# RWKV loop in another slot order with paired evictions, output stage in two overlapped passes

## What was changed

The loop keeps its 27 blocks of matmuls and its 48 transposes per chunk, in another order. Eight PSUM banks become four pairs; the two blocks of a squaring lie in one pair and are evicted by one instruction of 128x1024 (ScalarE for the squarings, VectorE with a joint mask for the two attention-like pairs). Buffers that were three deep are two deep. VectorE writes the bfloat16 state itself, and GpSimd takes the first inverse term (R0) and the decay of the float32 state. The block for y is computed with its operands exchanged, so that y comes out with features on the partitions and the output stage's 176 transposes per group go. The output stage works in two passes, where the second tile's centring overlaps the first tile's scaling, and the first tile's projection overlaps the second tile's scaling. The broadcasts by the indicator take two bfloat16 matmuls (high and low part) in place of one float32 matmul, in the output stage and in the front, where a ScalarE copy and a VectorE subtraction make the two parts. In the output stage GpSimd adds z1 and z2. Calls through small helpers are written out, which renames lines only.

```diff
-    m_su = sb("m_su", [128, 64], BF16)
-    m_il = sb("m_il", [128, 64], BF16)
-    m_sl = sb("m_sl", [128, 64], BF16)
-    m_id = sb("m_id", [128, 64], BF16)
+    msk = sb("msk", [128, 4, 64], BF16)
+    m_su, m_sl, m_il, m_id = (msk[:, i, :] for i in range(4))
     ind = sb("ind", [128, 8, 16], BF16)
-    indT = sb("indT", [16, 8, 128], F32)
+    indT = sb("indT", [16, 8, 128], BF16)
     Sst = sb("Sst", [128, 8, 64], F32)
-    Sbf = sb("Sbf", [128, 8, 64], BF16)
+    Sbf = sb("Sbf", [128, 2, 8, 64], BF16)
...
-    ps = [st.enter_context(nc.psum_tensor("ps%d" % i, [128, 512], F32)) for i in range(8)]
-    psb = [p[:].bitcast(BF16) for p in ps]
+    pp = [st.enter_context(nc.psum_tensor("pp%d" % i, [128, 1024], F32)) for i in range(4)]
+    ps = [pp[i // 2][:, i % 2 * 512:(i % 2 + 1) * 512] for i in range(8)]
+    psb = [p.bitcast(BF16) for p in ps]
...
+    lkb = (lp2(OB, 0), lp2(OB, 2))
+    lV = (lt(OB, 4), lt(OB, 5))
+    lNN = (lp2(OB, 6), lp2(OB, 8))
+    lMM = {1: (lp2(OB, 10),) * 2, 2: (lp2(OB, 12),) * 2, 3: (lp2(OB, 14), lp2(OB, 16)), 4: (lp2(OB, 18),) * 2}
+    lM5 = lt(OB, 20)
+    lAak = (lt(OB, 21), lt(o2, 0))
+    lArr = (lp2(o2, 2), lp2(o2, 4))
+    lR = ((lt(OA, 0), lt(OA, 1)), (lt(OA, 2),) * 2, (lt(OA, 3),) * 2, (lt(OA, 4), lt(OA, 5)), (lt(OA, 6), lt(OA, 7)), (lt(OA, 8),) * 2)
+    lW, lU = lt(OA, 9), lt(OA, 10)
...
+            def p_NN(c):
+                C = C0 + c
+                if c >= 1:
+                    w.wait_ge(*at("ld.arr", C - 1))
+                if c >= 2:
+                    w.wait_ge(*at("la.W", C - 2))
+                blk(2, [(ch(btT, c), ch(atT, c))])
+                blk(3, [(ch(atT, c), ch(btT, c))]).then_inc(*sig("lq.NN", C))
...
+            def square(mm, b):
+                blk(b, [(mm[:, 1], mm[:, 0])])
+                return blk(b + 1, [(mm[:, 0], mm[:, 1])])
+
+            def p_M1(c):
+                C = C0 + c
+                if c >= 1:
+                    w.wait_ge(*at("ld.R3", C - 1))
+                    w.wait_ge(*at("la.kb", C - 1))
+                w.wait_ge(*at("ld.NN", C))
+                square(lNN[C % 2], 0).then_inc(*sig("lq.M1", C))
...
+                blk(3, [(ch(atT, c), Sbf[:, (C - 1) % 2]), (lAak[C % 2], lV[C % 2])]).then_inc(*sig("lq.W", C))
...
+                a = lArr[C % 2]
+                blk(3, [(Sbf[:, (C - 1) % 2], ch(rtT, c)), (lU, a[:, 0]), (lV[C % 2], a[:, 1])]).then_inc(*sig("lq.Y", C))
...
             for s in range(13):
                 A, B, Z = s < 11, 1 <= s < 12, s >= 2
                 if A:
-                    p_kb(s)
-                    p_N(s)
-                    p_NT(s)
-                if Z:
-                    p_W(s - 2)
+                    p_NN(s)
                 if B:
-                    p_M(s - 1, 3)
-                    p_MT(s - 1, 3)
-                if A:
-                    p_aak(s)
-                    p_arb(s)
-                if Z:
-                    p_U(s - 2)
-                if B:
-                    p_R(s - 1, 3)
-                if A:
-                    p_M(s, 1)
-                    p_MT(s, 1)
+                    p_M4(s - 1)
                 if Z:
                     p_S(s - 2)
+                if A:
+                    p_M1(s)
                 if B:
-                    p_M(s - 1, 4)
-                    p_MT(s - 1, 4)
+                    p_R4(s - 1)
+                    p_M5(s - 1)
                 if Z:
                     p_Y(s - 2)
                 if A:
-                    p_R(s, 1)
-                    p_ark(s)
+                    p_R1(s)
+                    p_M2(s)
                 if B:
-                    p_R(s - 1, 4)
+                    p_aak(s - 1)
                 if A:
-                    p_M(s, 2)
-                    p_MT(s, 2)
+                    p_arr(s)
+                    p_v(s)
+                    p_M3(s)
                 if B:
-                    p_MT(s - 1, 5)
+                    p_R5(s - 1)
                 if A:
-                    p_v(s)
-                    p_R(s, 2)
+                    p_R2(s)
                 if B:
-                    p_R(s - 1, 5)
-
-        def out_a(g, t, hf):
-            c0, n = TT[t]
-
-            def tr(o):
+                    p_W(s - 1)
+                if A:
+                    p_kb(s)
+                    p_R3(s)
+                if B:
+                    p_U(s - 1)
+
...
+            def bcast_A(t, o):
+                n = TT[t][1]
                 if o >= 1:
-                    w.wait_ge(*at("uza.u_yc", g, t, o - 1))
+                    w.wait_ge(*at("ud.z1", g, t, o - 1))
                 elif t == 1:
-                    w.wait_ge(*at("uza.u_yc", g, 0, 7))
-                mm(ps[2][:, 0:n], cen[:], yTb[:, o % 2, 0:n]).then_inc(*sig("u_c", g, t, o))
-                if oi > 0:
-                    u_sum(g, t, o - 1)
-            u_sum(g, t, 4 * hf + 3)
-
-        def u_sum(g, t, o):
-            n = TT[t][1]
-            w.wait_ge(*at("uza.u_sq", g, t, o))
-            if o == 4:
-                w.wait_ge(*at("ula.u_rs", g, t, 0))
-            if o == 0 and t == 1:
-                w.wait_ge(*at("ula.u_rs", g, 0, 1))
-            mm(ps[3][0:8, 0:n], ind[:, o % 4, 0:8], ysq[:, o % 2, 0:n], o % 4 == 0, o % 4 == 3).then_inc(*sig("u_s", g, t, o))
-
-        def out_b(g, t, hf):
-            c0, n = TT[t]
-            w.wait_ge(*at("ula.u_rs", g, t, hf))
-            for oi in range(4):
-                o = 4 * hf + oi
-                if o >= 2:
-                    w.wait_ge(*at("uzd.u_z1", g, t, o - 2))
+                    w.wait_ge(*at("ud.z1", g, 0, 7))
+                w.wait_ge(*at("ud.lo", g, t))
+                e.matmul(ps[3][:, 0:n], indT[0:16, o, :], uh[0:16, 0:n], True, False)
+                e.matmul(ps[3][:, 0:n], indT[0:16, o, :], ul[0:16, 0:n], False, True).then_inc(*sig("uq.A", g, t, o))
...
+            w.wait_ge(*at("la.Y", 11 * g + 10))
+            w.wait_ge(*at("ld.Sb", 11 * g + 10))
+            w.wait_ge(*at("lp.Sf", 11 * g + 10))
+            w.wait_ge(*at("ld.s16l", g))
+            for o in range(8):
+                cen_mm(0, o)
+                if o >= 1:
+                    y_sum(0, o - 1)
+            y_sum(0, 7)
+            for o in range(8):
+                bcast_A(0, o)
+                cen_mm(1, o)
+                bcast_B(0, o)
+                if o >= 1:
+                    gate(0, o - 1)
+                    y_sum(1, o - 1)
+            gate(0, 7)
+            y_sum(1, 7)
...
+            for o in range(8):
+                bcast_A(1, o)
+                oproj(0, o)
+                bcast_B(1, o)
+                if o >= 1:
+                    gate(1, o - 1)
+                if o >= 2:
+                    norm3(0, o - 2)
...
+            gate(1, 7)
+            for o in range(8):
+                oproj(1, o)
                 if o < 2:
-                    w.wait_ge(*at("uzd.u_z1", g, t, 6 + o))
+                    norm3(0, 6 + o)
                 else:
-                    w.wait_ge(*at("o_res", g, i - 2))
-                for k in range(8):
-                    w.wait_ge(*at("uzd.u_z", g, t, k))
-                    m = mm(ps[b][:, 0:n], wt[:, k, (o % 4) * 128:(o % 4) * 128 + 128], rtT[t][:, k, 0:n], k == 0, k == 7)
-                m.then_inc(*sig("o_mm", g, i))
-                if o == 1:
-                    w.wait_ge(*at("uzd.u_z2", g, t, 7)) if t == 0 else w.wait_ge(*at("uzd.u_z", g, 1, 7))
-                if o >= 1:
-                    nrm(3, g, t, o - 1, *n3(g, t))
-            nrm(3, g, t, 7, *n3(g, t))
...
-        def out(g):
-            out_a(g, 0, 0)
-            out_b(g, 0, 0)
-            out_a(g, 0, 1)
-            out_b(g, 0, 1)
-            if g == 1:
-                samples_out()
-                w.wait_ge(*at("dvm.z_res"))
-                w.wait_ge(*at("acm.z_f"))
-            out_a(g, 1, 0)
-            oproj(g, 0)
-            out_b(g, 1, 0)
-            out_a(g, 1, 1)
-            out_b(g, 1, 1)
-            oproj(g, 1)
+                    norm3(1, o - 2)
+            norm3(1, 6)
+            norm3(1, 7)
...
+                w.on(e.activation(lMM[1][C % 2], pp[0][:].rearrange("p (a k n) -> p a k n", a=2, k=8), AF.Copy)).then_inc(*sig("la.M1", C))
...
+                w.on(e.tensor_tensor(lNN[C % 2], pp[1][:].rearrange("p (a k n) -> p a k n", a=2, k=8),
+                                     msk[:, 0:2, :].unsqueeze(2).to_broadcast([128, 2, 8, 64]), ALU.mult)).then_inc(*sig("ld.NN", C))
...
+                w.on(e.tensor_tensor(Sbf[:, C % 2], Sst[:], PC[:, :, c:c + 1].to_broadcast([128, 8, 64]), ALU.mult)).then_inc(*sig("ld.Sb", C))
...
+            def scaled(t, o):
+                n = TT[t][1]
+                w.wait_ge(*at("uq.A", g, t, o))
+                w.wait_ge(*at("ua.yc", g, t, o))
                 if o >= 2:
-                    w.wait_ge(*at("uzd.u_z3", g, t, o - 2))
+                    w.wait_ge(*at("ud.z", g, t, o - 2))
                 elif t == 1:
-                    w.wait_ge(*at("uzd.u_z3", g, 0, 6 + o))
```

(131 more changed lines are left out.)

909 lines of the change are left out of this document (423 added, 486 removed).

## The computation

```python
def _wkv7_step(S, inp):
    r_t, w_t, k_t, v_t, kk_t, a_t = inp
    sa = jnp.einsum('bhvk,bhk->bhv', S, -kk_t)
    S = (S * w_t[:, :, None, :] + sa[..., None] * (kk_t * a_t)[:, :, None, :]
         + v_t[..., None] * k_t[:, :, None, :])
    y = jnp.einsum('bhvk,bhk->bhv', S, r_t)
    return S, y
...
    y = jnp.moveaxis(ys, 0, 1)
    mu = jnp.mean(y, axis=-1, keepdims=True)
    var = jnp.mean(jnp.square(y - mu), axis=-1, keepdims=True)
    yn = ((y - mu) * lax.rsqrt(var + GN_EPS)).reshape(B, T, D_MODEL)
    yn = yn * gn_g.astype(f32) + gn_b.astype(f32)
    bonus = (jnp.sum(r * k * r_k.astype(f32), axis=-1, keepdims=True) * v).reshape(B, T, D_MODEL)
    out = ((yn + bonus).astype(h.dtype) * g) @ w_o
    return out, h[:, -1], S_final.astype(S0.dtype)
```

## Where the time went without the edit

| before | value |
|---|---|
| time, median of 3 runs (lowest to highest) | 3092.49 us (3088.69 to 3098.89) |
| the profiled execution's own time | 3093.8 us |
| span of the profiled core | 3092.2 us |
| TensorE, VectorE, ScalarE, GpSimd busy | 82%, 45%, 34%, 7% |
| chain that ended last | PE 63%, DVE 12%, ACT 8%, issue 7%, DMA 6% |
| 640 to 740 us (loop, group 0), five windows of 20 us: TensorE busy | 12.81, 13.79, 13.80, 15.56, 11.09 us |
| the same: granted clock | 0.82, 0.76, 0.74, 0.74, 0.96 |
| 1820 to 1840 us (output stage, group 1): TensorE busy; clock | 16.65 us of 20; 0.50 |
| 780 to 800 us (output stage, group 0): TensorE busy; clock | 16.66 us of 20; 0.50 |
| GpSimd, 128x512 float32 tensor-tensor | 1.353 us median (sample tokens, line 2112) |

### One profiled run, no edit

The page is one execution under the profiler, slowest core; times in us unless marked ns, Lnnn a source line. Parts: engine busy times, 40 slices in busy tenths (PEclk is TensorE's granted clock), DMA queues, the critical chain, the costliest instruction groups (busy, mean ns, idle before and its releaser), DMA issues.

```text
span 3092.2 us, 67910 instructions; the slowest of 8 cores (3063.4 to 3092.2 us)
## 1 busy us (share of the span) xinstructions
PE 2523.5 (82%) x28798; PEld 1648.0 (53%) x28798; DVE 1403.9 (45%) x2643; ACT 1058.5 (34%) x2122; POOL 225.0 (7%) x268
## 2 busy tenths in 40 slices
PE   4869996666886689799786678998979978668899
PEld 2536653565354455365355644665646635664456
DVE  5445256454443653533744534315353374453531
ACT  2133244355231031432334532313253334453321
POOL 1100000000003510000010000100000001000000
PEclk7989997777598889899777857999989978785899
DMA  8727234601084372460562022816246047102441
GB/s 164 110 36 114 43 56 80 105 4 33 12 116 84 112 138 32 69 104 13 84 95 45 4 43 37 128 44 128 42 70 96 15 82 111 30 4 42 63 64 38
DMA packets 169065, 208.02 MB, mean 67 GB/s; under 512 B 8860, under 2 KB 134044, under 8 KB 167843
## 3 DMA queue, kind: packets, MB, share of 16 engines
q0 software_dynamic: 151312, 170.40, 36.3%
q1 hardware_dynamic: 17459, 33.27, 3.6%
HBM read 353.08 MB, written 16.58 MB: 120 GB/s over the span
## 4 chain that ended last, share of the span: by engine, by line
PE 63%; DVE 12%; ACT 8%; issue 7%; DMA 6%; SPq 1%; POOL 1%; DVEq 0%; ACTq 0%; POOLq 0%
PE ps L340 61%; DVE AR L1455 7%; ACT AR L1029 7%; DVE AR L1458 3%; DMA ring<-w_r 3%; DMA ring<-w_in 2%; PE ps L693 1%; DMA AR<-g 1%; POOL AR L2112 1%; SPq L2227 1%; ACT L1026 1%; POOL AR L2116 1%; ACT sq L1029 0%; DVE AR L1462 0%; DMA o_wkvs<-AR 0%
## 5 line engine op out<-in xcount | busy, mean ns | idle before, releaser
L340 PE MATMUL ps<-AR 64*64 64x64 bf16 (+3 forms) x17760 | 1040.4, 236 | 134.0 <-issue 92.6
L340 PE MATMUL ps<-AR,ring 128*128 128x320 bf16 (+2 forms) x6016 | 1003.0, 325 | 115.7 <-ACT AR L1029 80.0
L340 PEld LDWEIGHTS ps<-AR 64*64 64x64 bf16 (+1 forms) x17760 | 758.2, 118 | 388.6 <-issue 149.3
L1029 ACT ACTIVATE AR<-ps 128x512 bf16<-128x512 f32 (+15 forms) x1175 | 590.5, 530 | 877.0 <-PE ps L340 672.8
L340 PEld LDWEIGHTS ps<-AR,ring 128*128 128x128 bf16 x6016 | 589.7, 101 | 478.1 <-issue 192.6
L1455 DVE TENSOR_TENSOR AR<-ps,AR 128x384 bf16<-128x384 f32 (+3 forms) x597 | 335.3, 567 | 499.7 <-ACT AR L1029 254.3
L1029 ACT ACTIVATE sq<-hT 128x384 bf16<-128x384 f32 (+2 forms) x240 | 113.2, 491 | 593.1 <-DVE hT L1455 547.4
L1029 ACT ACTIVATE AR<-ps,cT 128x320 f32<-128x320 f32 (+4 forms) x288 | 152.7, 559 | 329.8 <-PE ps L340 329.0
L1455 DVE TENSOR_TENSOR AR<-AR,ps 128x384 f32<-128x384 f32 (+6 forms) x241 | 124.5, 518 | 271.4 <-PE ps L340 166.7
L1455 DVE TENSOR_TENSOR hT<-ps,hT 128x320 f32<-128x320 f32 (+2 forms) x144 | 74.4, 519 | 358.8 <-PE ps L340 358.5
L1455 DVE TENSOR_TENSOR AR<-AR 128x384 f32<-128x384 f32 (+7 forms) x378 | 196.9, 540 | 88.8 <-POOL AR L2116 32.5
(11 more groups left out here) (152 smaller groups left out, 1474.8 us busy)
## 6 DMA issues: line engine op xcount, KB each, us to landing
AR<-w_out POOLq DMA_DIRECT2D x48, 1024.0 KB, 18.2
ring<-w_in POOLq DMA_DIRECT2D x48, 1024.0 KB, 10.8
ring<-w_pw POOLq DMA_DIRECT2D x24, 512.0 KB, 8.7
ring<-w_k POOLq DMA_DIRECT2D x12, 1024.0 KB, 9.8
ring<-w_r POOLq DMA_DIRECT2D x12, 1024.0 KB, 11.5
ring<-w_v POOLq DMA_DIRECT2D x12, 1024.0 KB, 12.5
AR<-xp SPq DMA_DIRECT2D x15, 512.0 KB, 9.5
y_p<-AR SPq DMA_DIRECT2D x15, 512.0 KB, 13.1
```

Source lines behind the costliest of these rows:

```text
L340: return e.matmul(out, lhsT=l, rhs=r, start=start, stop=stop)
L1029: return w.on(e.activation(out=out, in_=in_, func=func, **kw))
```

## Timing with the edit

The kernel now needs 4.6% less time.

The changed kernel took 2958.16 us (median of 4 runs, 2938.1 to 2984.0) against 3095.69 us (median of 4 runs, 3088.69 to 3131.6), 137.5 us less; the ratio is 0.9541, with a 95% interval of 0.946 to 0.9623. Some executions of any kernel here are slower, with the cores of one die at a lower clock, as the one of 2984.0 us, and the ratio leaves them out.

A forecast was written before the change was run, and what follows sets the result against it. The prediction took the loop as bound by TensorE's matmuls with pauses plus eviction waits, and the output stage by TensorE at half clock with float32 broadcasts. 3092 - 50 - 95 = 2947, said as 2950 us, range 2890 to 3025.

The forecast's parts named there:

- 95, 50 and 0 us: Whole kernel: forecast savings of 95 us in three output stages, 50 us in 33 loop chunks, 0 in the front.
- what holds the output stage: Output stage: VectorE's and GpSimd's chain per column block, about 2 us, keeps the rest of the freed time from being used.
- the paired evictions: Loop: with the new order they can take the 2.3 us a chunk above the floor; 1.5 us of it expected.
- pauses and waits as a sum: Loop: a fixed floor of 13.7 us a chunk including pauses, with 2.3 us of waits for single evictions above it.
- The largest term of the forecast: Output stage: float32 broadcasts of 46 us per group become two bf16 parts, say 20 us, which frees 26 us.
- The 46 us: Output stage: float32 broadcasts per group, 13.1 + 11.9 us at 384 columns and 21 us more scaled to 320 columns.
- The clock of 0.5: Output stage: TensorE busy over 80% at a granted clock of 0.5, half speed.
- 6 us a stage: Output stage: transposes that disappear and waits that the overlapped passes fill give 6 us more per group.
- a chain of 2 us per column block: Output stage: VectorE's and GpSimd's work per column block, about 2 us, limits how much freed time can be used.
- a floor of 13.7 us: Loop: 480 matmuls a chunk at (2.18 + 1.38) us per 125 need 13.7 us, before and after.
- The supply of instructions as the bound: Loop: about 125 small matmuls take 2.18 us, then TensorE pauses 1.38 us for nothing shown; this floor stays.
- The front: Front: a copy and a subtraction before each half roughly eat the faster broadcasts, so 0 gained.

## Afterwards

### Why the prediction was right, and where its terms were off

The forecast was 2950 us; the kernel took 2958.16 us against 3095.69 us. In the profiled executions the three output stages fell by 117 us, the three loops by 37 us, and the fronts rose by 4 us. Forecast were 95, 50 and 0 us. The total came so close in part by luck: the output stages gave 22 us more and the loops 13 us less than forecast, which offset each other, and the profiled execution gained some 18 us more than the median of the runs. Both stages were named rightly, but three steps of the mechanism failed: what holds the output stage, the paired evictions, and pauses and waits as a sum.

**The main cause is TensorE's time in the output stage.** The largest term of the forecast was TensorE time freed there by splitting the float32 broadcasts into two bfloat16 parts, and that is what the runs show: with only these broadcasts put back to float32 the kernel took 3014.54 us and the three stages grew by 61 us, about half of their 117 us, with TensorE's broadcast time going from 19.0 to 38.4 us a stage, its idle time staying 8.8 us and the clock 0.70 against 0.71. The forecast had the broadcasts fall from 46 to 20 us; they fell from 40.4 to 19.0 us, so the saving was put 5 us a stage too high. The 46 us were added up from busy times that overlap. The clock of 0.5 that it gave for the stage holds for stretches of 20 us; over the whole stage it was 0.62. One broadcast takes TensorE 1.57 us in float32 and 0.75 us in two parts, a factor of 2.1. The Trainium skill, FP8 and Floating Point Precision, TensorE Precision Notes, says that true FP32 takes 4 passes through the array; against two bf16 parts that would be an estimated factor of 2, and the trace agrees.

**The transposes and the idle time were put too low.** The forecast gave them 6 us a stage. Putting only the transposes and their copies back cost 5 us a stage, and 1.2 us more just ahead of it, for 6.1 us and 1.2 us of TensorE; the kernel took 2967.14 us. Between the two kernels idle time fell from 15.7 to 8.8 us a stage besides, and the rest of TensorE's work by 2.4 us, at a granted clock of 0.71 over the stage instead of 0.62. The forecast's reason for expecting no more, that a chain of 2 us per column block through VectorE and GpSimd holds the stage, was wrong: a block takes TensorE 2.68 us without a gap, and in the whole stage of 74 us TensorE waited 9.3 us for other engines on core 0.

**The overlap of the two tiles is not the cause.** With the passes one after the other the stages grew by 3 us in all, hardly more than they differ between runs, and the kernel took 2953.39 us. Of the 117 us the three edits account for 61 + 16 + 3 = 80. The other 37 us, some 12 a stage, go with what none of them undid: whole tiles in place of halves, so that the reciprocal deviation is awaited twice instead of four times per stage, two banks for centring instead of one, and GpSimd's addition in place of one by VectorE. In the trace 6.9 us of the 12 are idle time. Before, all 15.8 us of TensorE's waits on core 0 were for ScalarE; after, 1.3 us are for ScalarE, 6.4 for VectorE (4.5 of them for the reciprocal deviation) and 1.6 for GpSimd. As none was for VectorE before, GpSimd's addition took no wait away. No run undid these parts alone, and how much of the rest is a higher clock is open.

**The loop gave 37 us where 50 were expected, and not through the pairing.** The forecast took 1.5 of 2.3 us per chunk above a floor of 13.7 us; measured were 15.6 us before, so 1.9 us above the floor, and 14.5 us after, 1.1 us less. Some 4 of the 37 us are the first transposes of the output stage. "Paired evictions" was a wrong step: split into twelve single ones, they left the loops at 173 to 177 us, as they were. The supply of instructions as the bound was right: 48 more matmuls per chunk of 480 cost 1.55 us. But the forecast took the pauses in this supply as fixed and the waits for data as a sum on top. In 100 us of the loop on core 0 the change took the waits for data from 11.7 to 3.6 us, and the pauses grew from 19.8 to 28.1 us, so that idle time per chunk only went from 5.0 to 4.8 us. What got shorter is the busy time, 10.6 to 9.7 us per chunk, as the granted clock rose from 0.83 to 0.92; their product stayed at 8.8 to 8.9 us. Moving one block directly ahead of its reader shows both: a wait of 1.34 us per chunk comes in, idle time does not rise, the clock falls to 0.87 and the loops take 5.4 us more each, 16 us in all. That the clock rises because such waits are gone is borne out by this one edit; why it does is not shown, and what gave the remaining 17 us or so of the 37 was not taken apart.

**The front** was put at 0 and took 4 us more, 2.7 of them in group 0, where it took 148.6 us. In the six runs that left it alone it took 146.8 to 152.2 us there, so the size is uncertain; it was not taken apart.

### What to carry to other kernels

Where TensorE goes from one matmul to the next in a stage, its time falls with TensorE's work and hardly with the order: count float32 matmuls against indicators first, since two bfloat16 parts halved them here at the same shape. Where hundreds of tiny matmuls follow one another, count instructions: a tenth more of them cost a tenth of the loop, and a wait that lies beside such pauses is partly paid already, so that taking 8 us of waits out of 100 us left the idle time as it was, and the 7% that the loop gained came with the clock. Price a merge of evictions by what two single ones take back to back (on ScalarE 1.09 us against 1.02 us), not by twice one (0.60 us each).

### What the runs showed of the hardware

- In the loops the pauses of TensorE that no wait explains (median 1.27 us of those over 0.8 us, 28.1 us in 100 us on core 0) go with the packets of the instruction queue: one packet of 16.4 KB comes per 249 instructions of TensorE, and nine in ten of these pauses end 1.25 to 1.54 us after a packet has ended, on all cores. A wait for data shortens them: in the run with one block directly ahead of its reader, 10.2 us more of waits in 100 us stood against 9.8 us less of pauses. The Trainium skill, Runtime: NRT & Kernel Launch, Instruction fetch mechanics, says that instructions are refilled in blocks of 16 KiB, 256 instructions, at a cost "mostly hidden". The packets agree with the size; the cost here was not hidden. The times of the packets bear out that the pauses are this refill; no run changed the refill itself.
- The granted clock differed at the same share of busy time: in 100 us of the loop TensorE was busy 68.3 us before and 68.7 us after, at 0.80 and 0.88, means over stretches at its two levels of 1.2 and 2.4 GHz. In the loops, busy time per chunk times clock stayed at 8.8 to 8.9 us while the clock went from 0.83 to 0.92 and, with a wait put in, to 0.87.
